# Hybrid decoder block on eight cores: attention probabilities transposed by DMA, products a slot later, slots placed by columns, column groups summed singly

**Profile.** One profiled execution on the slowest core, in us unless ns is written; L12 is line 12 of the kernel. 1 busy time (PEld: TensorE's weight loads), 2 busy tenths in 40 slices (PEclk: granted clock), 3 DMA queues, 4 the chain that ended last, 5 costly groups with the idle time before them and its releaser, 6 DMA issues.

```text
span 2730.7 us, 47530 instructions; the slowest of 8 cores (2725.4 to 2730.7 us)
## 1 busy us (share of the span) xinstructions
PE 2657.7 (97%) x17528; PEld 1613.1 (59%) x17528; DVE 1469.4 (54%) x1922; ACT 750.4 (27%) x1760; POOL 552.1 (20%) x610
## 2 busy tenths in 40 slices
PE   6999999999999999999989999999999999999997
PEld 4666565664665566466556665666556646655653
DVE  1465458873454354255664553678635534543558
ACT  3654302330221122022256451034202202201212
POOL 3444200330100110010174441014101001001104
PEclk8999999999999999999999999999999999999999
DMA  9643463545634752654985327364464255345543
GB/s 169 112 63 48 81 152 62 80 82 84 98 56 69 107 76 45 94 89 63 148 215 97 57 40 167 65 99 72 93 100 78 43 89 93 58 74 94 88 75 124
DMA packets 65826, 245.76 MB, mean 90 GB/s; under 512 B 7362, under 2 KB 11586, under 8 KB 60610
## 3 DMA queue, kind: packets, MB, share of 16 engines
q0 software_dynamic: 50832, 199.95, 46.3%
q1 hardware_dynamic: 14772, 42.77, 4.6%
HBM read 425.85 MB, written 16.78 MB: 162 GB/s over the span
## 4 chain that ended last, share of the span: by engine, by line
PE 86%; issue 4%; DVE 4%; DMA 2%; ACT 2%; POOL 0%; DVEq 0%; SPq 0%; ACTq 0%; POOLq 0%
PE ps L500 45%; PE ps L508 14%; PE ps L657 13%; PE ps L623 6%; PE ps L647 5%; DVE arena L1068 1%; ACT arena L672 1%; DVE arena L954 1%; DMA arena<-w_out 1%; PE ps L533 1%; DMA arena<-sinks 1%; DMA arena<-x 1%; PE ps L520 1%; PE ps L544 1%; DVE arena L914 0%
## 5 line engine op out<-in xcount | busy, mean ns | idle before, releaser
L500 PE MATMUL ps<-arena 128*128 128x342 bf16 x8448 | 1230.9, 308 | 5.3 <-ACT arena L732 4.4
L500 PEld LDWEIGHTS ps<-arena 128*128 128x128 bf16 x8448 | 816.2, 97 | 418.6 <-issue 7.1
L742 ACT ACTIVATE arena<-ps 128x342 f32<-128x342 f32 x528 | 236.0, 453 | 1170.8 <-PE ps L500 1170.5
L508 PE MATMUL ps<-arena 128*128 128x384 bf16 (+4 forms) x3168 | 482.0, 311 | 26.9 <-DMA arena<-x 21.4
L657 PE MATMUL ps<-arena 128*128 128x512 bf16 (+1 forms) x2200 | 459.3, 371 | 7.6 <-DVE arena L1068 7.5
L508 PEld LDWEIGHTS ps<-arena 128*128 128x128 bf16 x3168 | 304.5, 98 | 189.5 <-issue 48.2
L1040 DVE TENSOR_SCALAR arena<-arena 128x1024 f32<-128x1024 f32 x176 | 132.0, 750 | 458.7 <-ACT arena L742 456.2
L657 PEld LDWEIGHTS ps<-arena 128*128 128x128 bf16 x2200 | 215.4, 98 | 250.4 <-issue 11.9
L1096 POOL DMA_DIRECT2D arena<-w_up x176 | 111.9, 641 | 931.4 <-PE ps L500 572.7
L1068 DVE TENSOR_TENSOR arena<-arena,ps 128x512 f32<-128x512 f32 (+1 forms) x200 | 129.3, 661 | 225.5 <-PE ps L657 159.7
L623 PE MATMUL ps<-arena 128*128 128x512 bf16 (+3 forms) x1360 | 240.6, 338 | 8.4 <-DMA arena<-w_out 6.4
(11 more groups left out here) (85 smaller groups left out, 1464.4 us busy)
## 6 DMA issues: line engine op xcount, KB each, us to landing
arena<-w_up POOLq DMA_DIRECT2D x176, 512.0 KB, 7.5
arena<-w_down POOLq DMA_DIRECT2D x64, 704.0 KB, 8.8
arena<-w_in POOLq DMA_DIRECT2D x68, 512.0 KB, 6.7
arena<-w_out POOLq DMA_DIRECT2D x16, 1024.0 KB, 11.9
out<-arena SPq DMA_DIRECT2D x15, 1024.0 KB, 4.2
arena<-xtm SPq DMA_DIRECT2D x6, 2048.0 KB, 33.7
arena<-ln SPq DMA_DIRECT2D x8, 1024.0 KB, 10.6
arena<-x POOLq DMA_DIRECT2D x16, 384.0 KB, 25.2
```

The costliest lines, as they stand in the source:

```text
L500: ins = pe.matmul(ps[:, b, 0:n], w[:, kc, :], src[:, kc, t0:t0 + n], start=(kc == 0), stop=(kc == KC - 1))
L508: ins = pe.matmul(ps[:, b, 0:n], w[:, kc, :], columns(u, kc, t0, n), start=(kc == 0), stop=(kc == KC - 1))
L742: act.activation(out=ubuf[:, 2 * (ch % 2) + h, t0:t0 + n], in_=ps[:, b, 0:n], func=AF.Copy).then_inc(free[b], 1)
```

**Starting point.**

| | before |
|---|---|
| time, median (range) | 2732.86 us (2732.24 to 3230.5) |
| profiled execution's own time | 2732.78 us |
| its span, slowest core | 2730.7 us (cores 2725.4 to 2730.7) |
| TensorE matmul (PE) busy | 2657.7 us, 97% |
| TensorE weight load (PEld) busy | 1613.1 us, 59% |
| VectorE (DVE) busy | 1469.4 us, 54% |
| ScalarE (ACT) busy | 750.4 us, 27% |
| GpSimd (POOL) busy | 552.1 us, 20% |
| chain that ended last | PE 86%, issue 4%, DVE 4%, DMA 2%, ACT 2% |
| mean DMA rate | 90 GB/s |

**Reference program.**

```python
def reference(x, w_in, attn_sinks, short_conv_w, w_out, ln1_g, ln1_b,
              ffn_w_up, ffn_conv_w, ffn_w_down, ln2_g, ln2_b):
    # x (2, 8192, 2048) float32; 16 query heads and 2 key/value heads of 64; window 128; D_FF 5632
    proj = jnp.einsum("bsd,de->bse", x, w_in[0])
    q, k, v, gate_b, gate_c, h = jnp.split(proj, split_pts, axis=-1)
    q = rope(q.reshape(b, s, N_Q_HEADS, HEAD_DIM), positions)
    k = rope(k.reshape(b, s, N_KV_HEADS, HEAD_DIM), positions)
    attn = sliding_window_gqa(q, k, v, attn_sinks[0])     # softmax over 128 keys and one sink per head
    conv = gate_b * causal_depthwise_conv(gate_c * h, short_conv_w[0])
    mix = jnp.concatenate([attn, conv], axis=-1)
    y = jnp.einsum("bsm,md->bsd", mix, w_out[0])
    x = layer_norm(DEEPNORM_ALPHA * x + y, ln1_g[0], ln1_b[0])
    u = jnp.einsum("bsd,df->bsf", x, ffn_w_up[0])
    u = causal_depthwise_conv(u, ffn_conv_w[0])
    a, g = jnp.split(u, 2, axis=-1)
    y = jnp.einsum("bsf,fd->bsd", jax.nn.silu(a) * g, ffn_w_down[0])
    return layer_norm(DEEPNORM_ALPHA * x + y, ln2_g[0], ln2_b[0])
```

**Modification.** The four TensorE transposes of a step's probabilities become one DMA transpose issued by SyncE, from the probabilities in SBUF to a new SBUF tile `probT`, for every step with 128 queries; the four steps with 2 queries keep TensorE. Masking (`split`) moves from `a - 2` to `a - 3` and the products from `a - 3` to `a - 4`, with four buffers of probabilities in place of three. Slots are placed by the columns that the projections have done, also in the middle of a projection group. The first 512 columns of `wo` (and of the last `dn` round of unit 0) are two groups of 256 in place of one of 512. A piece of two ring places may begin at any even place; two pieces of a group swap their order where that is needed. The second unit begins with k, v and q0 alone, the first products of `wo` wait only for those B tiles that they read, and the first group of the last `dn` round is given its banks by row.

```diff
--- before.py
+++ after.py
@@ -189,7 +189,9 @@
         cs = [za.get(F32, [512]) for _ in range(2)]
         chbuf = [za.get(F32, [T + 4]) for _ in range(2)]
         cacc = [za.get(F32, [MW]) for _ in range(2)]
-        prob = [za.get(BF16, [512]) for _ in range(3)]
+        za.cur += -(za.cur - base["Z"]) % 64
+        prob = [za.get(BF16, [512]) for _ in range(4)]
+        probT = [za.get(BF16, [4, 128]) for _ in range(3)]
         pdp = [za.get(BF16, [2, 512]) for _ in range(2)]
         taps = (za.get(F32, [MW]), tap1)
         ga = Alloc(base["G"], G)
@@ -262,6 +264,8 @@
         expd = signal("expd")
         sink_in = signal("sink_in")
         prob_ready = signal("prob_ready")
+        divided = signal("divided")
+        probT_in = [signal("probT_in%d" % i, 16) for i in range(3)]
         ln_step = signal("ln_step")
         sd_ready = signal("sd_ready")
         normed = signal("normed")
@@ -284,7 +288,7 @@
         ROWS = [[HALO] + list(range(NB)), list(range(NB))]
 
         PAIRS = ((0, 1), (2, 3), (4, 5), (6, 7))
-        MIXED = ((0, 1), (2,), (3,), (4, 5), (6, 7))
+        MIXED = ((0,), (1,), (2,), (3,), (4, 5), (6, 7))
 
         def groups(u, q=None):
 
@@ -307,8 +311,8 @@
                 head = [("k", 0, 0), ("v", 0, 0), ("q", 0, 0), ("k", 0, 1), ("v", 0, 1), ("q", 0, 1), ("q", 1, 0), ("q", 1, 1),
                         ("k", 0, 2), ("v", 0, 2), ("q", 0, 2), ("q", 1, 2)]
             else:
-                head = [(name, j, t) for t in range(NT) for name, j in (("k", 0), ("v", 0), ("q", 0), ("q", 1))]
-            return head + [("q", j, t) for j in range(2, 8) for t in range(NT)]
+                head = [(name, j, t) for t in range(NT) for name, j in (("k", 0), ("v", 0), ("q", 0))]
+            return head + [("q", j, t) for j in range(1 if u else 2, 8) for t in range(NT)]
 
         def columns(u, kc, t0, n):
 
@@ -329,7 +333,7 @@
                         groups += [("C", cc, t), ("H", cc, t)]
                 if cc:
                     groups += [("B", cc - 1, t) for t in range(len(BT[u]))]
-            nslots = len(STEPS[u]) + 3
+            nslots = len(STEPS[u]) + 4
             order, s, due = [], 0, []
 
             def slot():
@@ -337,13 +341,23 @@
                 if due:
                     order.append(due.pop(0))
 
+            width = [(BT if kind == "B" else CT)[u][t][1] for kind, _, t in groups]
+            whole = 2 * sum(width[1:-1])
+            done = -2 * width[0]
             for g, item in enumerate(groups):
                 while due and item == ("B", due[0][1], 0):
                     order.append(due.pop(0))
+                done += width[g]
+                if s < nslots and s * whole <= done * (nslots - 1):
+                    order.append(("half", item, 0))
+                    while s < nslots and s * whole <= done * (nslots - 1):
+                        slot()
+                        s += 1
                 order.append(item)
+                done += width[g]
                 if item[0] == "H" and item[2] == len(CT[u]) - 1:
                     due += [("tap", item[1], 1), ("tap", item[1], 0)]
-                while s < nslots and s * (len(groups) - 2) <= g * (nslots - 1):
+                while s < nslots and s * whole <= done * (nslots - 1):
                     slot()
                     s += 1
             while s < nslots:
@@ -353,7 +367,7 @@
 
         def row_tail(rows, behind, lead):
 
-            early, late = MIXED[:3], MIXED[3:]
+            early, late = MIXED[:4], MIXED[4:]
             order = [(g, r) for g in early for r in rows]
             order += [(g, r) for g in late for r in rows[:lead]]
             order += [(g, r) for r in rows[lead:len(rows) - behind] for g in late]
@@ -405,10 +419,8 @@
         wplan, wlast, wseq = {}, {}, []
         pos = [0]
 
-        def place(key, src, shape, halves, last_group, of_four=False):
-            if halves == 2:
-                step = 4 if of_four else 2
-                pos[0] += -pos[0] % step
+        def place(key, src, shape, halves, last_group):
+            pos[0] += -pos[0] % halves
             slot = pos[0] % NHS
             pos[0] += halves
             wplan[key] = (slot, shape)
@@ -416,6 +428,11 @@
             for i in range(halves):
                 wlast[slot + i] = last_group
 
+
+        def in_slots(pieces):
+
+            start = pos[0] + pos[0] % 2
+            return pieces if len(pieces) == 1 or start % NHS < NHS - 2 else pieces[::-1]
 
         FIRST = [((1, "k"), win_d[0]), ((1, "v"), win_d[1]), ((1, "q", 0), win_d[2])]
         for i, (key, src) in enumerate(FIRST):
@@ -433,9 +450,9 @@
                         place((u, name, cc), win_d[10 + 3 * cc + k], [KC, 128], 1, (u, name, cc, len(CT[u]) - 1))
                 if cc:
                     place((u, "B", cc - 1), win_d[9 + 3 * cc], [KC, 128], 1, (u, "B", cc - 1, len(BT[u]) - 1))
-            for n in range(ND):
-                g, = [g for g in groups(u) if n in g]
-                place((u, "wo", n), wout_d[n], [KC, NW], 2, (u, "wo", g, NB - 1), g[0] % 4 == 0 and n == g[0])
+            for g in groups(u):
+                for n in in_slots(g):
+                    place((u, "wo", n), wout_d[n], [KC, NW], 2, (u, "wo", g, NB - 1))
             for q in range(FQ):
                 for ch in range(q * CQ, (q + 1) * CQ):
                     for h in range(2):
@@ -446,14 +463,16 @@
                     spare, ahead = {6: 1}, (6,)
                 else:
                     spare, ahead = {4: 0, 5: 1, 6: 2, 7: 3}, (5,)
-                for n in list(ahead) + [n for n in range(ND) if n not in ahead]:
-                    if n in spare:
-                        key = (u, "dn", q, n)
-                        wplan[key] = ("last%d" % spare[n], [CQ, NW])
-                        wseq.append((key, wdn_d[q, n], [] if n in ahead else [(u, "up", FCH - 1, len(FT) - 1, 1)]))
-                        continue
-                    g, = [g for g in groups(u, q) if n in g]
-                    place((u, "dn", q, n), wdn_d[q, n], [CQ, NW], 2, (u, "dn", q, g, NB - 1), g[0] % 4 == 0 and n == g[0])
+                for n in ahead:
+                    wplan[u, "dn", q, n] = ("last%d" % spare[n], [CQ, NW])
+                    wseq.append(((u, "dn", q, n), wdn_d[q, n], []))
+                for g in groups(u, q):
+                    for n in in_slots([n for n in g if n not in spare]):
+                        place((u, "dn", q, n), wdn_d[q, n], [CQ, NW], 2, (u, "dn", q, g, NB - 1))
+                    for n in g:
+                        if n in spare and n not in ahead:
+                            wplan[u, "dn", q, n] = ("last%d" % spare[n], [CQ, NW])
+                            wseq.append(((u, "dn", q, n), wdn_d[q, n], [(u, "up", FCH - 1, len(FT) - 1, 1)]))
 
         def landed(eng, key):
 
@@ -500,13 +519,14 @@
                     ins = pe.matmul(ps[:, b, 0:n], w[:, kc, :], src[:, kc, t0:t0 + n], start=(kc == 0), stop=(kc == KC - 1))
                 ins.then_inc(full[b], 1)
 
-            def projected(u, b, w, t0, n, landing=None):
-                for kc in range(KC):
+            def projected(u, b, w, t0, n, landing=None, part=range(KC)):
+                for kc in part:
                     if landing is not None and kc % 4 == 0:
                         x_part = x_in[landing][kc // 4]
                         pe.wait_ge(x_part.s, x_part.at(u))
                     ins = pe.matmul(ps[:, b, 0:n], w[:, kc, :], columns(u, kc, t0, n), start=(kc == 0), stop=(kc == KC - 1))
-                ins.then_inc(full[b], 1)
+                if kc == KC - 1:
+                    ins.then_inc(full[b], 1)
 
             def scores(u, s):
                 p, i = STEPS[u][s]
@@ -530,14 +550,17 @@
                 pe.wait_ge(prob_ready.s, prob_ready.at((u, s)))
                 pT = ps[:, b, :].bitcast(BF16)
                 for g in range(4):
-                    ins = pe.transpose(pT[:, g * nq:(g + 1) * nq], prob[s % 3][0:nq, g * 128:(g + 1) * 128], ident[0:nq, 0:nq])
+                    ins = pe.transpose(pT[:, g * nq:(g + 1) * nq], prob[s % 4][0:nq, g * 128:(g + 1) * 128], ident[0:nq, 0:nq])
                 ins.then_inc(full[b], 1)
 
             def weighted(u, s):
                 p, i = STEPS[u][s]
                 nq = queries(i)[1]
                 b = begin((u, "O", s), OB)
-                taken(pe, (u, "PT", s))
+                if nq == 2:
+                    taken(pe, (u, "PT", s))
+                else:
+                    pe.wait_ge(divided.s, divided.at((u, s)))
                 for kv in range(2):
                     p0 = 64 * kv
                     prev = vc[:, p0:p0 + 64] if u and i == 2 else v[:, i - 1, p0:p0 + 64]
@@ -594,29 +617,39 @@
                     for i in (4, 5, 6, 7, 8):
                         pe.wait_ge(const_in[i].s, 16)
                 ns = len(STEPS[u])
+                begun = {}
                 for kind, a, t in conv_order(u):
-                    if kind == "slot":
```

(74 more changed lines are left out.)

**Predicted.** TensorE was taken to bound the kernel, busy 2657.7 of 2730.7 us. Transposes 21, w_out wait 5 and VectorE and ScalarE waits 2, less 4 of costs, gave 24 us less: 2708 us, range 2694 to 2728.

**Effect.** The kernel now needs 1.2% less time.

| | before | after |
|---|---|---|
| time, median (range) | 2732.66 us (2732.24 to 3230.5) | 2699.69 us (2698.25 to 2700.69) |
| ratio of after to before | | 0.9879, 95% interval 0.986 to 0.9899 |
| span of the profiled execution | 2730.7 us | 2698.3 us |
| TensorE matmul busy | 2657.7 us | 2635.3 us |
| VectorE busy | 1469.4 us | 1528.0 us |

The kernel became 33 us faster (2732.66 - 2699.69), 1.2%: clear of noise, and within 2%. Comparisons leave out disturbed executions, in which some cores show a lower clock than the others: the one of 3230.5 us above, and in the experiments one of four of e1, e2 and e5, two of four of e4, and four of fourteen of the kernel before. TensorE lost 22.4 us of busy time, and its gaps shrank from 73.0 to 63.0 us (span less busy).

What follows compares the result with a forecast made beforehand.

Steps and rivals of the forecast that it cites:

- 21 us less 4 us of new costs: Slots: 256 transposes leaving TensorE save 21 us over 64 steps, against about 4 us of added costs.
- The later products: Slots: products placed later lengthen no chain that ends the stage; no gain was given for them.
- the term of 17 us: Slots: the 21 us saved by the transposes less the 4 us of new costs.
- The 4 us of costs: About 4 us for extra switches and for weight loads that share the DMA with the transposes.
- 10.4 us to land: Slots: time from probabilities ready at 241.08 to their masking one slot later at 251.5, open to the DMA transpose.
- The stall of 1.5 us in every step: Slots: DMA transposes over 10.4 us stall VectorE and scores in 64 steps, adding 96 us; slower by over 2%: chance 0.07.
- The waits, forecast as 7 us: 5 us less from w_out loading at the output projection, 2 us less from waits for VectorE and ScalarE.

Runs made afterwards that it cites:

- e1: Kernel after with the transposes of the 64 full steps back on TensorE, first in the slot; 2707.98 us.
- e2: Kernel after with the first 512 columns again one group and the pieces at their old ring places; 2714.79 us.
- e5: Kernel before with only the 64 full transposes by DMA, masking and products a slot later; 2715.05 us.
- e4: Kernel after with the first group of each last down round again taking PSUM banks in turn; 2701.88 and 2704.92 us.

**Why the prediction was right.**

**The main cause.** Two causes of about the same size made the kernel 33 us faster. One is that TensorE no longer transposes the probabilities: put alone into the kernel before, the DMA transposes with masks and products a slot later took 17.4 us off it; putting only the transposes back on TensorE in the finished kernel, at their old place in the slot, cost 11.4 us. The other is the finer start of the output projection and of the last down round (two groups of 256 columns, and pieces at any two places of the ring): undone alone, with the transposes left as they are, it cost 15.1 us. The other parts (slots placed by columns, banks by row, the waits for single B tiles, the order of the first projections) come to nothing in sum: the kernel before with the DMA transposes took 2715.05 us, and the kernel after without the finer start 2714.79 us.

**The transposes, forecast as 21 us less 4 us of new costs: right in size, and in unit 1 for the reason given.** The 17.4 us of the transposes with later products, added alone, meet the 17. A slot of unit 1 takes 0.68 us on TensorE from the scores to the next projection, and 1.01 us with the transposes between scores and products. That is 0.33 us per step and 10.5 us per unit; unit 1's slots lost 10.2 us of busy time. In unit 0 TensorE lost 8.0 us of busy time (205.6 to 197.6) and 1.2 us of idle time; but only 3.0 us of these 9.2 came back when the transposes alone went back to TensorE.

**The later products: they lengthen no chain, as forecast, but the prediction gave them no worth of their own.** With the transposes kept on TensorE in their old place in the slot, but masks and products a slot later and slots placed evenly, unit 0's slots took 206.1 us against 212.3 before. Idle time there fell from 6.7 to 1.5 us. The kernel after has 5.5 us idle in that stage, so about 4 us of what it saves on TensorE is spent waiting for the scores' banks and the masks. This is why 17.4 us came when transposes and later products were added together, and only 11.4 us went when the transposes alone were undone. So the term of 17 us was met in part by something else than the transposes' own time: in unit 0 that is luck. The 4 us of costs came too, but as these waits: TensorE waited for no weights in the slots, and each slot has one change between shapes of matmul less than before. How the 5 us of idle time divides between the later products and the even slots was not tried.

**That the DMA transpose has 10.4 us to land: right nearly always.** It landed in 4.6 us in the median and 10.8 us at worst, on one core. VectorE waited for it 6 times in 64, for 11.5 us in all, and TensorE for 3.8 us. The stall of 1.5 us in every step, which would have made 2804 us, did not come.

**That the first 512 columns of the output projection can be split into two groups of 256 for nothing: right within half a microsecond.** 1024 matmuls of 256 took 112.6 us, 0.110 us each, half of the 0.220 us of one of 512 (112.8 us for 512). In unit 0, where the old kernel had no wait for w_out, the output projection became 0.5 us longer (131.6 to 132.1 us).

**The waits, forecast as 7 us (5 for w_out, 2 for VectorE and ScalarE): this term was mis-sized, and it is why 33 us came and not 24.** Three seams of the program gave about 16 us by the medians of the cores: 5.5 us of idle time at the end of unit 1's slots, 2.6 us in its output projection, 5.3 us in the last down round and 2.7 us in the first projections of unit 1. I had counted the idle time that the waits show, and not what stands behind a wait. In the kernel before, windows of its slowest core around the three waits read so (stretch, length, busy of PE, PEld, DVE, ACT, POOL, clock, DMA share, GB/s):

```profile
1321.00:1325.00 4.00, 0.72 (x4) 0.10 (x2) 3.69 (x7) 3.38 (x3) 1.06 (x2) 0.95 1.12 168
1325.00:1329.00 4.00, 3.63 (x22) 2.83 (x23) 3.69 (x7) 0.00 (x0) 0.00 (x0) 0.63 1.02 164
...
1400.00:1403.00 3.00, 3.00 (x11) 1.33 (x10) 0.18 (x1) 2.92 (x6) 3.00 (x4) 0.50 0.99 105
```

```profile
1666.00:1672.00 6.00, 0.19 (x2) 0.00 (x0) 0.56 (x1) 0.00 (x0) 1.06 (x2) 0.78 1.04 178
1672.00:1680.00 8.00, 7.88 (x28) 3.25 (x29) 0.42 (x1) 0.23 (x1) 0.00 (x0) 0.74 0.97 154
```

TensorE stood nearly idle from 1321.7 to 1325.4 and from 1666.2 to 1672.1, and three times for 1 to 2 us before 1399.4. Behind each of these came a stretch in which the granted clock was 0.50, that is 1.2 GHz in place of 2.4: from 1324.6 to 1328.0, from 1399.7 to 1403.1 and from 1669.3 to 1676.1 in the trace's clock records. A stretch at half speed loses half of the time in which TensorE works in it: 2.6 us of work in the first (from 1325.4), 3.4 in the second, 4.0 in the third (from 1672.1), so 1.3, 1.7 and 2.0 us. The busy time of the three stages fell by about that for the same work: 78.7 to 77.0, 73.5 to 71.8 and 118.2 to 115.9 us. In the kernel after none of the three stretches is there. So a wait of 3.7 us cost 5.3, and one of 5.9 us cost 8.1.

**Why these waits went, forecast in part: half right.** The prediction gave the gain in the last down round to the banks taken by row and to even slots. With the banks in turn again that stage was 0.7 us longer, no more; with the first 512 columns as one group again and the old places in the ring it was 7.3 us longer. For the wait for w_out it took both parts: with single groups and the old ring places the wait left the start of the output projection, but 3.7 us appeared inside it, behind rows of x that came late. The 2.7 us in the first projections of unit 1 are there with the old groups and ring, and with the old banks as well. Among the parts of the change that act there, the order of those projections (k, v and q0 alone first) is what is left, but it was not tried by itself.

**What stays open.** The even placing of the slots by columns was not run by itself. Between two kernels that differ by it, by the banks, by the waits for single B tiles and by the order of the first projections, the slots differ by 1.7 us in unit 0 (204.2 and 202.5) and 1.2 us in unit 1 (197.7 and 196.5), so about 3 us is what it can be given with the DMA transposes, if the other three do nothing there. With the transposes on TensorE its worth is not known.

**What to carry to other kernels.**

Where TensorE is the limit, small helper matmuls are priced by the stretch that they occupy between their neighbours, and a DMA that has a whole turn of the pipeline to land can take them over; first ask whether they fill a wait that comes back when they leave. A wait of some microseconds on TensorE can cost its own length and half of the work that then runs at half clock (3.7 us cost 5.3 here, and 5.9 us cost 8.1), so the first group after a seam should need the smallest piece that can be loaded early. When a part is undone to price it, its place in the order has to be restored too: the transposes put back at another place of the slot measured 8 us, in their old place 11 us.

**What the runs showed of the hardware.**

**The order of TensorE's operations has a price.** TensorE works here on three forms of tile: 128 x 128 (projections, transposes), 64 x 128 (scores) and 128 x 64 (products). From the last matmul of a projection to the first scores it is 0.255 us from start to start, to a transpose 0.156 us. The start-to-start time holds the earlier matmul's own time, which is 0.163 us for 384 columns, 0.109 us for 256 and 0.056 us for a transpose. So a projection of 384 columns goes over to a transpose, of the same form, with nothing added (0.163 us), and to the scores with 0.095 us (0.258 us). The other changes of form add the same: transpose to scores 0.152 - 0.056 us, transpose to products 0.149 - 0.056 us, products to projection 0.205 - 0.109 us. With the transposes first a slot has three changes of form, with the transposes between scores and products four: four transposes of 0.056 us and one change of form are 0.32 us, the price of a step's transposes there. By the change of form alone 32 slots differ by 32 x 0.095 = 3.0 us, and putting the transposes first was worth just that in unit 1 (200.6 to 197.6 us). The Trainium skill, "TensorEngine Tiling (Array Packing)", section Key Properties, says that changing the tiling mode drains TensorE. The trace agrees that every change of form costs, 0.093 to 0.096 us here; it does not show that it is a drain.

**A DMA transpose occupies the engines for longer than its bytes suggest.** The view of the DMA of the kernel after, for 100 us in which SyncE's queue carried 18 transposes and nothing else (queue: packets, MB, share of 16 engines):

```profile
q1 hardware_dynamic: 9792, 2.36, 16.5%
...
arena<-arena SPq DMA_TRANSPOSE x18, 3.4
```

These are 544 packets for one transpose, and 16.5 us / 18 = 0.92 us of all 16 engines, 143 GB/s for 131 KB. But loads of weights ran beside most of them. The same view from 1591 to 1596 us, where one transpose ran alone:

```profile
q1 hardware_dynamic: 544, 0.13, 11.7%
...
arena<-arena SPq DMA_TRANSPOSE x1, 2.3
```

Alone it takes 0.117 x 5 = 0.58 us of all 16 engines, 225 GB/s, and lands in 2.3 us; beside loads it lands in up to 10.8 us. The Trainium skill, "Advanced Engine Details and Errata", section X-Bar Transpose (TRN2), expects 350 to 400 GB/s per core. Here it is 225 GB/s alone and 143 GB/s beside loads of weights, for transposes of 128 x 512 within SBUF, and the measurement decides.

**Masks read from SBUF made VectorE wait for GpSimd.** Reading the transposed tile from PSUM a mask took 0.426 us at most; reading it from SBUF it took 0.426 us in the median, but 0.76 us in the mean (96.8 us for 128) and 2.565 us at worst. Timelines of VectorE and of GpSimd, kernel after:

```profile
1568.82 1.76 DVE L938 TENSOR_TENSOR arena<-arena 128x512 bf16<-128x512 bf16 x2
```

```profile
1569.26 1.03 POOL L1164 TENSOR_TENSOR arena<-arena 128x512 bf16<-128x512 bf16 x1
```

Two masks take 0.76 us elsewhere; here they end at 1570.58, 0.29 us after the GpSimd operation that ends at 1570.29. The Trainium skill, "SBUF — State Buffer", section "SBUF: two separate sides", says that a VectorE operation with two SBUF inputs and a GpSimd operation that reads SBUF lock each other out for a whole instruction. The trace agrees. VectorE's busy time in unit 1's slots is 132.9 us with it and 107.9 us with the transposes on TensorE and read from PSUM; nearly all of these 25 us lie in the masks (49.0 and 24.2 us), and they are nearly all hidden behind TensorE.
